# State increments of a gated linear recurrence: keys of 64 rows against keys of 128 rows with a zero half

### Which function is being tuned?

```
k = 1.0 - fg
b = jnp.cumsum(logf, axis=3)
b_last = b[..., CHUNK - 1:CHUNK, :]
A = jnp.where(causal, jnp.einsum('bhntd,bhnsd->bhnts', q_intra, k_intra), 0.0)
o_intra = jnp.einsum('bhnts,bhnse->bhnte', A, v)
dS = jnp.einsum('bhnsd,bhnse->bhnde', k * jnp.exp(b_last - b), v)
decay = jnp.exp(b_last[..., 0, :])

def step(S, inp):
    dec, ds = inp
    return dec[..., None] * S + ds, S

o_inter = jnp.einsum('bhntd,bhnde->bhnte', q * jnp.exp(b), S_prev)
o = o_intra + o_inter
```

### What does the change do?

`a_KT` grows from 384 to 512 columns. It is cleared whole before the first head. The first two blocks of keys are copied so that the first one has rows 64 to 127 zero (the lower half of block 1), the second is copied in its first 64 rows (the lower half of block 2), a third block of columns holds rows 64 to 127 of block 1 with rows 0 to 63 zero, and the meta tokens move to columns 384 to 511. All four state products of a head take 128 rows of keys and 128 rows of values, and the semaphore between the lower and the upper halves is gone. VectorE makes three copies of keys for each head in place of two.

```diff
-            a_KT = [sb(ph, f"a_KT{s}", [P, 384]) for s in range(2)]
+            a_KT = [sb(ph, f"a_KT{s}", [P, 512]) for s in range(2)]
...
-                dve.tensor_copy(a_KT[s][:, 0:256], PS[:, 2, 128:384]).then_inc(S("a_k"), 1)
-                dve.tensor_copy(a_KT[s][0:16, 256:384], PS[0:16, 2, 0:128]).then_inc(S("a_k"), 1)
+                dve.tensor_copy(a_KT[s][0:64, 0:256], PS[0:64, 2, 128:384]).then_inc(S("a_k"), 1)
+                dve.tensor_copy(a_KT[s][64:128, 256:384], PS[64:128, 2, 128:256]).then_inc(S("a_k"), 1)
+                dve.tensor_copy(a_KT[s][0:16, 384:512], PS[0:16, 2, 0:128]).then_inc(S("a_k"), 1)
...
-                own_last(dve.memset(a_KT[s][:, 256:384], 0.0))
+                own_last(dve.memset(a_KT[s][:, :], 0.0))
...
-            def a_rows(t, blk, rows=None):
-
-                if blk == 0:
-                    return t[:, 256:384]
-                r = slice(0, 128) if rows is None else rows
-                return t[r, 128 * (blk - 1):128 * blk]
+            def a_rows(t, blk):
+
+                return t[:, 128 * ((blk - 1) % 3):128 * ((blk - 1) % 3) + 128]
...
-                    pe.wait_ge(S("a_k"), 2 * h)
+                    pe.wait_ge(S("a_k"), 3 * h)
...
-                pe.wait_ge(S("a_k"), 2 * (h + 1))
+                pe.wait_ge(S("a_k"), 3 * (h + 1))
                 pe.wait_ge(S("a_v"), 2 * (h + 1))
                 if h >= 1:
                     pe.wait_ge(S("a_state"), 4 * h)
-                lower, upper = slice(0, 64), slice(64, 128)
-                for c, blk, rows in ((0, 0, None), (1, 1, lower), (3, 2, lower), (2, 1, upper)):
-                    if rows == upper:
-
-                        ins.then_inc(S("a_ds_lower"), 1)
-                        pe.wait_ge(S("a_ds_lower"), h + 1)
-                    ins = pe.matmul(PS[:, 6, 128 * c:128 * c + 128], a_rows(kt, blk, rows), a_rows(vt, blk, rows),
+                for c, key, blk in ((0, 3, 0), (1, 0, 1), (3, 1, 2), (2, 2, 1)):
+                    ins = pe.matmul(PS[:, 6, 128 * c:128 * c + 128], kt[:, 128 * key:128 * key + 128], a_rows(vt, blk),
                                     start=True, stop=True)
                 ins.then_inc(S("a_ds"), 1)
```

### Where does the old version spend its time?

The page is one execution under the profiler, slowest core; times in us unless marked ns, Lnnn a source line. Parts: engine busy times, 40 slices in busy tenths (PEclk is TensorE's granted clock), DMA queues, the critical chain, the costliest instruction groups (busy, mean ns, idle before and its releaser), DMA issues. The chain is left out here.

```text
span 2840.9 us, 53209 instructions
## 1 busy us (share of the span) xinstructions
PE 2735.8 (96%) x21454; PEld 2628.4 (93%) x21454; DVE 1570.4 (55%) x1868; ACT 1170.1 (41%) x1345; POOL 64.6 (2%) x59
## 2 busy tenths in 40 slices
PE   8999999999999999999999997989999999999998
PEld 8999898999988988999999994479999999999998
DVE  6445666564455665667654444556565555554443
ACT  5333465443343554433344442024354444443332
POOL 0000011010000000100000000000010000000000
PEclk9999999999999999999999997999999999999999
DMA  6555322545544334555555550025555555555553
GB/s 216 173 177 177 131 93 75 166 157 178 171 148 135 121 109 142 180 198 178 177 181 189 188 181 23 15 70 186 189 167 189 186 184 185 177 193 185 185 182 123
DMA packets 123699, 445.96 MB, mean 157 GB/s; under 512 B 13594, under 2 KB 15925, under 8 KB 123440
## 3 DMA queue, kind: packets, MB, share of 16 engines
q1 hardware_dynamic: 122208, 438.82, 47.0%
q0 software_dynamic: 1360, 5.27, 0.6%
HBM read 441.94 MB, written 2.10 MB: 156 GB/s over the span
## 5 line engine op out<-in xcount | busy, mean ns | idle before, releaser
L1611 PE MATMUL PS<-XH,hi 128*128 128x256 f32 (+1 forms) x5152 | 1466.0, 285 | 37.3 <-DVE lo L891 20.5
L1613 PE MATMUL PS<-XH,lo 128*128 128x256 f32 (+1 forms) x5152 | 1460.7, 284 | 0.0
L1612 PE MATMUL PS<-XL,hi 128*128 128x256 f32 (+1 forms) x5152 | 1460.1, 283 | 0.0
L891 DVE TENSOR_TENSOR lo<-raw,hi 128x1024 fp32r<-128x1024 f32 x728 | 898.8, 1249 | 853.9 <-ACT hi L467 842.7
L467 ACT ACTIVATE hi<-raw 128x1024 fp32r<-128x1024 f32 x728 | 762.0, 1057 | 1007.2 <-PE PS L1613 966.9
L1611 PEld LDWEIGHTS PS<-XH,hi 128*128 128x128 f32 x5152 | 975.1, 189 | 42.0 <-issue 28.4
L1612 PEld LDWEIGHTS PS<-XL,hi 128*128 128x128 f32 x5152 | 975.3, 189 | 0.1
L1613 PEld LDWEIGHTS PS<-XH,lo 128*128 128x128 f32 x5152 | 974.6, 189 | 0.0
L1673 PE MATMUL PS<-XH,hi 128*128 128x256 f32 (+1 forms) x768 | 229.4, 299 | 2.6 <-DVE XL L946 2.6
L1675 PE MATMUL PS<-XH,lo 128*128 128x256 f32 (+1 forms) x768 | 220.3, 287 | 0.0
L1674 PE MATMUL PS<-XL,hi 128*128 128x256 f32 (+1 forms) x768 | 219.7, 286 | 0.0
(11 more groups left out here) (329 smaller groups left out, 1602.9 us busy)
## 6 DMA issues: line engine op xcount, KB each, us to landing
raw<-stream SPq DMA_DIRECT2D x828, 512.0 KB, 3.6
H<-h_in SPq DMA_DIRECT2D x4, 544.0 KB, 8.2
y_win<-windows POOLq DMA_DIRECT2D x2, 1024.0 KB, 5.5
out<-H SPq DMA_DIRECT2D x4, 512.0 KB, 3.5
dftm<-dft POOLq DMA_DIRECT2D x1, 1024.0 KB, 5.8
w<-w POOLq DMA_DIRECT2D x2, 512.0 KB, 6.8
ml_m<-mask_ml POOLq DMA_DIRECT2D x1, 512.0 KB, 3.9
a_m<-masks_a POOLq DMA_DIRECT2D x1, 272.0 KB, 6.4
```

The lines of the kernel that those rows point to most:

```text
L891: dve.tensor_tensor(lo[s][:, :], raw[s][:, :], hi[s][:, :].bitcast(F32), ALU.subtract)\
L1611: pe.matmul(PS[:, bank, 0:n], w_hi, x_hi, start=start, stop=False)
L1612: pe.matmul(PS[:, bank, 0:n], w_hi, x_lo, start=False, stop=False)
L1613: return pe.matmul(PS[:, bank, 0:n], w_lo, x_hi, start=False, stop=stop)
```

### What were the times without the change?

| what | value |
|---|---|
| median of three runs | 2843.58 us |
| profiled execution, its own time | 2843.16 us |
| its span in the trace | 2840.9 us |
| TensorE (PE) busy | 2735.8 us, 96% |
| VectorE (DVE) busy | 1570.4 us, 55% |
| ScalarE (ACT) busy | 1170.1 us, 41% |
| granted TensorE clock, mean | 0.985 of full speed |
| 345 to 435 us: PE, DVE busy in 90 us | 89.55 us, 54.78 us |
| 435 to 495 us: PE, DVE busy in 60 us | 55.82 us, 44.53 us |

### What happened to the run time?

About level: a run takes 0.14% less time than it did.

The kernel after takes 2840.54 us (median of 20 runs, 2839.37 to 2842.59), the kernel before beside it 2844.02 us; the ratio is 0.9986, with a 95% interval of 0.998 to 0.9993. In a second measurement on another occasion it was 0.9984 (0.9975 to 0.9993). So the change saves some 4 us, about half of the 8.4 us forecast, and the time lies above the range.

A forecast was written before the change was run, and what follows sets the result against it. The prediction took the first mixer's 16-head stage to be bound by TensorE: 9.1 us saved on state products less 0.7 us for the clearing gave 8.4 us, so 2835.2 us, with a range of 2832.5 to 2839.5.

The forecast's parts named there:

- That TensorE's state products shrink, and by what: State products of the first mixer's 16 heads: eight passes take 0.92 us, not 1.49; 16 x 0.57 = 9.1 us saved.
- That VectorE costs nothing: In the heads' stage VectorE is busy two thirds and releases TensorE early enough, so nothing is counted.
- What the third copy takes: The added key copy costs VectorE about 0.27 us in each head, as the 16-row copy does.
- The way to a slower kernel: In the heads, the excess stays and longer copies delay masked scores and states: 5 us more, 2848.6 us; slower 0.03.
- The larger clearing: Ahead of the first head's chain, clearing 512 columns adds at most 1.0 us for two; 0.7 us taken.
- That no later engine takes anything back: Behind the heads' stage the rest is bound by TensorE too, so the whole 8.4 us stays saved.

### Why the forecast failed, and where it held

The forecast was a gain of 8.4 us; measured were 3.5 us between the medians (2844.02 to 2840.54 us), 4 us by the ratio of 0.9986. The saving on TensorE was larger than forecast, and about half of it was lost in new waits for VectorE and ScalarE, which the forecast had put at nothing. That the first error hides a part of the second in the time is luck.

**That TensorE's state products shrink, and by what.** It held, and the term was set too small. The forecast put the eight passes of a head at 0.92 us in place of 1.49, a saving of 0.57 us; from first matmul to the next line's they now take 0.88 us, and a head without a wait is 0.70 us shorter (10.35 against 11.05 us). The forecast counted from matmul to matmul. Before, the next line's weight load began together with its matmul (both at 405.40 us); now it begins 0.11 us earlier (390.21 and 390.32), so that by the weight loads the way is 0.90 us in place of 1.62. The Trainium skill states in "TensorEngine Tiling (Array Packing)", section "Tiling Modes", that a change of the tiling mode drains TensorE. The traces fit that, if products of 64 rows count as another mode: between weight loads that follow one another undisturbed 0.11 us pass, at each of the two changes of height 0.31 us (403.91 to 404.22 and 405.09 to 405.40), and ahead of the upper half, with its wait of 0.25 us, 0.43 us. With 128 rows throughout all of that is gone. The semaphore and the height went in one change, and no run took them apart.

**That VectorE costs nothing.** This is the step that failed. The forecast said that VectorE is busy two thirds of the stage and releases TensorE early enough, so nothing was counted for it. Busy shares don't show that VectorE and ScalarE pass each head to and fro. In one head of the trace VectorE finishes a group of heads, makes the next head's differences, ScalarE waits 7.08 us for those, VectorE in turn 2.61 us for ScalarE, and only behind that come the states for which TensorE waits. With heads shorter by 0.70 us TensorE overtook that round: of the 10.5 us saved in the stage from the first to the last state products (148.8 to 138.3 us without waits) 5.3 went into more waits (2.0 to 7.3 us), and the stage became 5.2 us shorter, 150.8 to 145.6. The trace of the kernel before had the sign: VectorE's key copies there come 11.79, 12.15 and 12.16 us apart in three heads of a group, where TensorE's heads take 11.05.

The main cause of the missing gain is the work of VectorE and ScalarE on each group of four heads (SiLU of the gate, the norm's logarithm and exponential, the products that finish the outputs), together with a smaller part of the third copy. With that work left out for the first three groups on VectorE alone, the kernel after has a stage of 141.8 us, 3.8 us less; left out on both engines, 139.9 us, 5.7 us less, and the time is 0.9966 of before (0.9954 to 0.9977). In the kernel before, leaving VectorE's part out saves 0.24 us: the work had been hidden behind TensorE and came to light with the change. So without VectorE's part the change saves 8.8 us of the stage (150.55 to 141.78) in place of 5.2. The parts are not independent: taking the third copy away alone makes the stage 2.0 us shorter, and the sum of 2.0 and 5.7 is more than the 7.3 us of waits. How the rest divides between them is open.

**What the third copy takes.** The forecast put it at 0.27 us on VectorE in each head, the time of the 16-row copy; it lengthens VectorE's part of a head by 0.44 us (0.97 against 0.53 us from the first copy to the masked scores). Copies that start at partition 0 begin up to 0.08 us before the one ahead has ended (405.57 + 0.41 against 405.90 in the kernel before). The copy that starts at partition 64 begins 0.03 us after its forerunner's end (402.55 + 0.41 against 402.99), and so does the one behind it (402.99 + 0.29 against 403.31). The Trainium skill, "VectorE: DVE Perf Modes", section "Two Vector instructions with no wait between them", has the rule as a model: an instruction whose input or output starts in another quadrant of 32 partitions than the last input or output in the same memory (SBUF or PSUM) starts only when all earlier ones have finished. The trace agrees, by those two gaps. Put into the kernel before, where TensorE has nothing to gain, the copy brings the time to 1.0012 (1.0003 to 1.0021). The stage of that profile is 2.5 us longer, of which 1.5 us go with a granted clock that fell for some microseconds (0.64 from 440 to 444 us) and about 1.0 us with waits.

**The way to a slower kernel.** The forecast saw it in copies that delay the states on which TensorE's outputs wait, while the state products stay as long as they were. The first half came true in part: without the third copy the stage is 2.0 us shorter. The second did not, since a head without a wait became 0.70 us shorter.

**The larger clearing.** The forecast took 0.7 us for it. The two clearings take 485 ns each in place of 165, together 0.64 us more, and the first head's wait for GpSimd's product grew by 0.8 us while the wait for VectorE behind it fell by 0.1 to 0.3. The size was right: 0.5 to 0.7 us net.

**That no later engine takes anything back.** This failed in small things. The wait of the output product for its last inputs from VectorE grew from 2.1 to 2.6 us, as these don't come earlier when the last head's products are shorter. And in the stretch behind it the granted clock was below 1.00 in both profiles of the kernel after: 1.3 us were lost there in the one, where the lead over the kernel before shrank from 4.9 to 3.7 us, and 2.8 us in the other. Over all eight profiles the clock fell there in four of the five with the longer wait and in one of the three with the shorter, so the change may make it likelier; that is not settled.

### What carries over to other kernels?

When one engine is busy almost throughout, as TensorE is here with 96%, a shorter step on it is worth its full time only in the stretches in which every other engine's round is shorter still; read that round, from one head's hand-over to the next with its waits on both sides, and not the busy shares. Work that comes only with every fourth head lengthens the round in a few heads alone, and a mean hides it. One head of TensorE that was already longer than its neighbours (11.25 against 9.54 us) gave it away here. But the largest new wait, 12.42 us where 10.35 were due, came in a head that showed nothing before (11.06 us), so take the intervals of the other engines' landmarks too: 12.16 us between two key copies against TensorE's 11.05. And a copy that is added to a round is to be costed by the spacing of starts in the trace, not by the duration of one instruction: 0.44 us here, and not 0.27.

### What did the runs show of the hardware?

- Eight passes of 64 and 128 rows in turn cost 1.49 us, eight of 128 rows 0.88 us at the same granted clock of 1.00. Half of the rows being zero costs nothing in a pass: 275 ns at the median against 273.
- Two VectorE copies of 64 and of 16 rows, 128 columns each, take 0.29 and 0.28 us: rows cost almost nothing, a start at another partition costs the overlap with the neighbours (0.03 us after the end of the one ahead in place of 0.08 us before it).
- After a wait of TensorE of 2.1 to 2.6 us ahead of the output product the granted clock fell to half (0.50 from 488 to 492 us in the slowest profile of the kernel after, the 1.2 GHz level) in some executions and not in others, with either length: the matmuls of the output product then start every 0.23 us in place of 0.13 (488.22, 488.44 and 488.67 us against 492.98, 493.11 and 493.23). It also fell behind a wait of 1.91 us within the heads, with the third copy in the kernel before, and not behind one of 1.98 us there in the kernel after. No run here told what decides it.
